# First layer's experts in 48 units instead of 50: 32 single and 16 double, two doubles last

## What was changed

One tuple changes: the first layer's list of units. Before, it is 8 singles and then 14 times (single, single, double): 36 singles, 14 doubles, 50 units. After, it is 4 singles, 14 times (single, single, double), then 2 doubles: 32 singles, 16 doubles, 48 units. The second layer's list (4 singles, 6 times the mixed three, 18 doubles) stays. The table that gives ranks and row limits to the places is made from the same list, so four more experts have a limit of 64 rows.

```diff
 def unit_list(l):
 
-    alone, mixed, paired = ((8, 14, 0), (4, 6, 9))[l]
+    alone, mixed, paired = ((4, 14, 1), (4, 6, 9))[l]
     sizes = [1] * alone + [1, 1, 2] * mixed + [2, 2] * paired
     assert sum(sizes) == NE
     return [(sum(sizes[:v]), n) for v, n in enumerate(sizes)]
```

## The computation

```python
def route(xf, w_r, bias):
    scores = jax.nn.sigmoid((xf @ w_r).astype(F32))
    choice = scores + bias.astype(F32)
    ...                                        # best 4 of 8 groups, then the top 8 experts: eidx
    w = jnp.take_along_axis(scores, eidx, axis=-1)
    w = w / (jnp.sum(w, axis=-1, keepdims=True) + 1e-20) * ROUTED_SCALE
    return eidx, w

def swiglu(x, wg, wu, wd):
    return (jax.nn.silu(x @ wg) * (x @ wu)) @ wd

def moe(h, w_r, b_r, wg, wu, wd, swg, swu, swd):
    eidx, w = route(h, w_r, b_r)
    return swiglu(h, swg, swu, swd) + routed_experts(h, eidx, w, wg, wu, wd)
```

## Baseline

| | before |
|---|---|
| median of 3 runs | 2317.2 us (2316.27 to 2317.91) |
| profiled execution, its own time | 2314.58 us |
| its span | 2312.7 us |
| PE busy | 2029.3 us (88%) |
| PE weight loads busy | 951.4 us (41%) |
| DVE / ACT / POOL busy | 660.0 / 425.5 / 584.2 us |
| DMA moved | 589.18 MB, mean 255 GB/s |
| granted TensorE clock, mean | 0.942 |

### Profiler output for the unedited kernel

How to read it: one execution, slowest core, us unless ns; L and a number is a source line. 1 busy time by engine, 2 the same in 40 slices (tenths; PEclk the granted TensorE clock), 3 DMA queues, 4 the chain that set the end, 5 groups by cost and what they waited for, 6 DMA issues and landing times. The chain is left out here.

```text
span 2312.7 us, 20119 instructions
## 1 busy us (share of the span) xinstructions
PE 2029.3 (88%) x7249; PEld 951.4 (41%) x7249; DVE 660.0 (29%) x1730; ACT 425.5 (18%) x885; POOL 584.2 (25%) x605
## 2 busy tenths in 40 slices
PE   5999999989889999999999379976879999788881
PEld 2664544444444444444444134433434444333330
DVE  4224220352461222222121154145441111111104
ACT  2210011330201221112111011043112111111111
POOL 2000000000003454555444100000024555545431
PEclk9999999999989999999999789988889999999996
DMA  9126312250517999999999652161348999999994
GB/s 328 61 73 215 113 43 73 102 190 18 218 64 273 341 395 417 408 404 402 380 399 370 266 194 92 40 214 73 159 190 319 398 394 406 375 418 410 403 377 176
DMA packets 134678, 589.18 MB, mean 255 GB/s; under 512 B 23866, under 2 KB 24677, under 8 KB 81392
## 3 DMA queue, kind: packets, MB, share of 16 engines
q0 software_dynamic: 84224, 465.89, 50.8%
q1 hardware_dynamic: 46992, 118.57, 14.0%
q10 hardware_dynamic: 3360, 3.37, 0.5%
HBM read 580.41 MB, written 51.38 MB: 273 GB/s over the span
## 5 line engine op out<-in xcount | busy, mean ns | idle before, releaser
L817 PE MATMUL ps<-arena 128*128 128x512 f32 (+5 forms) x3282 | 1348.8, 572 | 47.6 <-DMA arena<-in_hy_freq 11.9
L817 PEld LDWEIGHTS ps<-arena 128*128 128x128 f32 (+2 forms) x3282 | 624.4, 205 | 657.7 <-issue 589.2
L1100 PE MATMUL ps<-arena 128*64 128x512 f32 x1216 | 290.7, 633 | 63.4 <-DMA arena<-in_exp_w_up,arena 63.4
L2152 DVE SCALAR_TENSOR_TENSOR arena<-ps,arena 128x256 f32<-128x256 f32 x90 | 60.4, 671 | 634.4 <-ACT arena L1562 634.4
L2292 POOL DMA_INDIRECT arena<-in_exp_w_gate,arena x122 | 123.3, 1010 | 402.7 <-PE ps L1100 202.3
L2329 POOL DMA_DIRECT2D h_rows<-arena x6 | 3.2, 537 | 824.1 <-DVE arena L1715 824.1
L1100 PEld LDWEIGHTS ps<-arena 128*64 128x64 f32 x1216 | 98.5, 145 | 230.3 <-issue 230.3
L824 PE MATMUL ps<-arena 128*128 128x128 f32 x535 | 97.0, 298 | 95.8 <-DVE arena L1705 39.5
L1395 ACT ACTIVATE arena<-ps 128x512 f32<-128x512 f32 (+3 forms) x185 | 98.6, 546 | 437.4 <-PE ps L817 255.4
L1562 ACT ACTIVATE arena<-ps 128x256 f32<-128x256 f32 x90 | 34.7, 386 | 662.0 <-PE ps L817 331.2
L2145 DVE COPY arena<-ps 128x512 f32<-128x512 f32 x90 | 62.3, 692 | 313.0 <-PE ps L817 179.3
(11 more groups left out here) (215 smaller groups left out, 895.9 us busy)
## 6 DMA issues: line engine op xcount, KB each, us to landing
arena<-in_w_ada SPq DMA_DIRECT2D x24, 2048.0 KB, 8.9
arena<-y_rows POOLq DMA_DIRECT2D x24, 1024.0 KB, 6.5
arena<-in_ab_w_in SPq DMA_DIRECT2D x9, 2048.0 KB, 9.8
arena<-in_da_w_in SPq DMA_DIRECT2D x6, 2048.0 KB, 10.4
arena<-in_ab_w_out SPq DMA_DIRECT2D x3, 2048.0 KB, 7.5
arena<-in_exp_w_gate SPq DMA_DIRECT2D x6, 1024.0 KB, 19.3
arena<-in_exp_w_up SPq DMA_DIRECT2D x6, 1024.0 KB, 21.4
arena<-in_exp_w_down SPq DMA_DIRECT2D x6, 1024.0 KB, 23.4
```

The costliest lines, as they stand in the source:

```text
L817: mm = nc.tensor.matmul(dst, l, r, start=(i == 0), stop=(i == last))
L1100: mm = nc.tensor.matmul(dst[j * HALF_SLOTS:(j + 1) * HALF_SLOTS, :], x[:, c * P + j * HALF_SLOTS:c * P + (j + 1) * HALF_SLOTS], w[j][:, :, ...
L2152: V.scalar_tensor_tensor(out=act_chunks(act[:, i, :]), in0=pairs_of(ps[:, 2 + i, ED:2 * ED]), scalar=slot_w[:, v:v + 1], in1=pairs_of(gsil ...
```

## A guess before measuring

The prediction took TensorE and weight loads as nearly level in the first layer's expert stage, with transfers setting the later pace. 47 us saved less 37 us added gives 10, less 2 for waits: 2317 - 8 = 2309 us, range 2304 to 2316.

## On the chip

Run time went down by 0.65%.

| | before | after |
|---|---|---|
| median | 2316.73 us (4 runs) | 2301.93 us (4 runs, 2298.36 to 2302.79) |
| ratio after / before | | 0.9935, 95% interval 0.9919 to 0.9951 |
| profiled execution, its own time | 2314.58 us | 2301.45 us |
| its span | 2312.7 us | 2299.7 us |
| PE / PEld busy | 2029.3 / 951.4 us | 2016.2 / 941.3 us |

The change makes the kernel 15 us faster (11 to 19 by the interval). The page after shows the same bytes and 13 us less of busy TensorE.

The account below looks back on a forecast made before the run.

Parts of the forecast that it names:

- TensorE's 23.6 us are not what is won; past the lead an expert costs 9.2 us.: First layer's expert stage: two units fewer free 23.6 us of TensorE, but past four filled slots an expert costs 37.0/4 = 9.2 us.
- A double costs TensorE the same as a single.: First layer's expert stage: a single unit and a double unit each cost TensorE 11.8 us.
- Four singles at the front, 47 us.: Front of the first layer's expert stage: taking away four singles saves about 4 x 11.7 = 47 us.
- The remaining singles keep the lead, less 2 us for waits that begin earlier and a less smooth end.: Four remaining singles keep the lead of full slots; 2 us off for earlier waits among mixed units and ending on doubles.
- Two doubles at the end, four experts at 9.2 us, 37 us.: End of the first layer's expert stage: two added doubles, four experts at 9.2 us, cost 37 us.
- the 18.4 us of the forecast: End of the first layer's expert stage: one added double, two experts at the forecast's 9.2 us each.
- The way to the other side.: A double's expert has over 64 rows, so the overflow loop recomputes the first layer's experts: some 8500 us; slower overall 0.16.
- The other way, a lost lead with 13 periods of 37.0 us: First layer's mixed periods: all 13 take 37.0 us, which costs 10 us, and the time stays at 2317 us.

## Looking back

### Why the prediction was wrong

The forecast was 2309 us, 8 us less, in a range of 2304 to 2316; the measured time is 2301.93 us, 15 us less (11 to 19). A single is a unit of one expert, a double or pair a unit of two; experts sit in four weight slots, and a slot is loaded anew only when its unit's products have read it. A mixed period is two singles and a double, four experts.

**The main cause of the measured gain.** TensorE is relieved of two units of 11.7 us, 23.4 us in all, and about 11 of them come back because the transfers of the weights cannot follow where the doubles were added. The stage of the first layer's experts fell from 601.5 to 588.8 us, by 12.7. With the run-time loads of exp_w_gate left out of the first layer in both kernels, the same change shortened the stage by 22.0 us, nearly the whole 23.4; with half of the gate-and-up products left out and every byte moved, by 3.3 us. So the same edit is worth 22, 12.7 or 3.3 us as the transfers get light, stay as they are, or are clearly the heavier side.

**"TensorE's 23.6 us are not what is won; past the lead an expert costs 9.2 us."** This held, with a small slip: the products at 798.70 and the pair at 810.37 are 11.7 us apart and not 11.8, so two units are 23.4. With TensorE's busy time in a late period cut from 35 to about 30 us, four experts still took 37.3 us, against 37.0 in the kernel before. The late stretches move 393 to 395 GB/s and the fullest periods 410 to 417. The Trainium skill (DMA: Bandwidth & Descriptors, "Where 436 GB/s comes from") puts the ceiling of the ports into SBUF at 435 GB/s, and the 417 of this trace lie under it. It also says that about 358 GB/s, HBM's figure for a core, binds between HBM and SBUF; here one core alone moved 417, and the measurement decides.

The 9.2 us are not bytes alone. About the same bytes, 14.6 MB, took 35.3 us in the early periods and 37.0 in the late ones, which have a gap: from 1133 to 1170 us the transfers fell to 315 GB/s for 7 us between stretches of 414 and 420, right after GpSimd had waited 4.9 us for the pair's products to read their slots. At most 2 us of the 37 are this gap, and whether the slots or the transfers make it was not isolated. The run with halved products does not settle it, since the pair's products there took 6.4 us and not 3.5, at a granted clock of 0.50.

**"A double costs TensorE the same as a single."** This held: 32 products of a double take 7.09 us, 16 of a single 7.03, in both traces, at full granted clock. The Trainium skill (TensorEngine Tiling (Array Packing), "Key Properties") says that different tiles can load weights and multiply in parallel, and the trace agrees: the products of a double, twice as many in the two column halves, take 0.06 us more.

**"Four singles at the front, 47 us."** Measured 46.3.

**"The remaining singles keep the lead, less 2 us for waits that begin earlier and a less smooth end."** The lead was kept better than that: the 13 mixed periods took 470.9 us after 470.5, and with one double more at the end and six singles in front, 470.6. Four or six singles guarded the lead as well as eight.

**"Two doubles at the end, four experts at 9.2 us, 37 us."** This is the step that failed, with the 2 us taken off beside it. The end of the stage grew by 33.2 us, not by 37 and 2 more. I priced the added experts at the pace of the late periods and let the tail behind them stand as it was. Neither came out so:

- From the last pair of the mixed threes to the second added pair, four experts, it took 35.0 us and not 37. The first added pair came after 20.6 us: TensorE stood idle for 8.86 us until exp_w_up had landed, 24.6 us behind its issue. The second came 14.4 us later and waited for no weights. With the gate loads left out, where nothing waits, the two distances are 11.7 and 12.0 us. The 2.4 us above 12.0 are the first pair's products, 9.47 us where 7.09 is usual, in a stretch with a granted clock of 0.83.
- The tail behind the last pair's start took 15.2 us instead of 17.0: before, the last pair's products took 8.73 us instead of 7.09, at a granted clock of 0.91.

That the first added double is the dear one was confirmed by a run with one of them: it cost 19.7 us there, with a wait of 8.33 us, and the second adds 13.5. Idle transfers are not the reason for these two prices. Before, the last mixed period moved 333 GB/s and the 17 us behind it 85, so there was room. But in the mixed stretch one added double already takes up most of it (188.9 MB where 185.7 were carried; with two, 189.3), and it costs more than the 18.4 us of the forecast. The first added pair needs the slots of the two singles ahead of the last mixed pair, and only that pair is left to work on while its weights come. That this sets its price is read from these lines; no run isolated it.

**The rest, 2 us.** The stage explains 12.7 of the 14.8 us between the medians, and the two profiled spans differ by 13.0. The profiled execution of before is itself 2.2 us under its median. The stage's gain alone would put the forecast at 2304.5 us, just inside its range; it takes this remainder to leave it, and I give it no cause.

**The way to the other side.** The overflow loop, the several milliseconds that I had priced at 8500 us, did not run, and no run shows its price: the chain of units is followed at once by the combine, and the second layer starts 10 us earlier than before. It was closer than the time shows. Counted with the reference's own routing on its inputs of seed 0, the largest expert in a double has exactly 64 rows after the change (63 before), and the next pair to be moved holds one of 68. The other way, a lost lead with 13 periods of 37.0 us, did not happen either.

**What stays open.** With the two added doubles right behind the four singles the kernel took 2298.99 us and its stage 583.2 us, 5.6 less than with the doubles last. The medians are 3 us apart and their intervals overlap, so whether the place of the doubles matters is not settled; it is not what the gain comes from.

### What to carry to other kernels

Where one engine and the transfers are nearly level, price a saving stage by stage: what leaves a stretch paced by the engine counts in full, what is added where the transfers are behind is paid in waits for its weights. At the end of a stage follow each added unit by itself: when its slot comes free, how long its load takes to land (here about 24 us), and which engine is idle meanwhile. One wait can pay for two units. And when you halve one side's work to see whether it sets the pace, read in the trace whether its time was halved too.

### What the runs showed of the hardware

The share of busy DMA engines was no measure of room by itself in this kernel. Between the singles before, it stood at 0.86 with 313 GB/s; in the full stretch it was 1.01 with 417 GB/s and late 0.98 with 395. GB/s told the room to be a quarter where the share told it to be a seventh.

TensorE, when it waited for weights in every period, was granted less clock: 0.88 from 780 to 1260 us with half of the gate-and-up products, against 0.96 to 1.00 in the periods of the kernel before. The loss falls on the pairs: after 5.12 us of idle time, the 4 us from 1075 to 1079 stand at 0.50, the lower of its two levels (1.2 and 2.4 GHz). The 16 products of a double took 5.0 to 6.7 us in this stretch, where half of 7.09 is 3.5. The period stayed at 37 us even so, but work cut by half was not time cut by half.

```profile
780.00:1260.00 480.00, 374.12 (x1404) 169.11 (x1402) 93.55 (x287) 91.59 (x195) 231.70 (x227) 0.88 0.96 394
```
